# Prompt attention: the order of normalising, maxima, pair copies and last transposes

## The edit

VectorE's loop now normalises the previous double before it takes the next one's maximum; the key copies of double 7 stay behind that double's maximum. The pair copies, which stood ahead of the loop, are split: the forgetting-attention pairs after the first normalising, the two halves of the rotary rows in turns 3 and 4, each with a signal of its own (so the counts waited for become 3 and 4). TensorE turns the rotary queries ahead of the latent query matmuls, and ScalarE copies them in that order; the wait for the latent queries' copies moves from ahead of the prompt attention to ahead of the decode attention. In the loop's turn 8 the last transposes of probabilities come ahead of the values of the double before, and the turning of the cached latents goes behind both, on TensorE and ScalarE alike. No computation is added or left out.

```diff
--- before.py
+++ after.py
@@ -732,6 +732,13 @@
             for g in range(4):
                 latent_keys(g)
 
+            pe.wait_ge(qrope_ready, NT)
+            for c in range(2):
+                ps = open_bank(pe, ("qrT", c))
+                for t in range(NT):
+                    i = pe.transpose(ps[:, P * t:P * t + P], qrope[:, t, 4 * c:4 * c + 4, :], ident)
+                done(i, ("qrT", c))
+
             for g in range(4):
                 pe.wait_ge(free(("qn", g)), count(("qn", g)))
             for c in range(2):
@@ -743,12 +750,6 @@
                                g == 0, g == 3)
                         if g == 3:
                             done(i, ("ql", odd, c))
-            pe.wait_ge(qrope_ready, NT)
-            for c in range(2):
-                ps = open_bank(pe, ("qrT", c))
-                for t in range(NT):
-                    i = pe.transpose(ps[:, P * t:P * t + P], qrope[:, t, 4 * c:4 * c + 4, :], ident)
-                done(i, ("qrT", c))
 
 
             def scores(u, unit):
@@ -846,15 +847,13 @@
                     if i < NU // 2:
                         double_scores(2 * i)
                     between_doubles(i)
-                    last = i == NU // 2
-                    if last:
-                        double_values(2 * i - 4)
-                        turn_latents(0)
                     if 1 <= i <= NU // 2:
                         for u in (2 * i - 2, 2 * i - 1):
                             turn(u, UNITS[u])
-                    if i >= 2 and not last:
+                    if i >= 2:
                         double_values(2 * i - 4)
+                    if i == NU // 2:
+                        turn_latents(0)
 
             def pipeline(units, u0, between=None):
                 n = len(units)
@@ -873,9 +872,6 @@
                 pe.wait_ge(free(("fkT", g)), count(("fkT", g)))
             for key in ["cumP", "krT", ("ckvT", 0), ("ckvT", 1), ("qrT", 0), ("qrT", 1)]:
                 pe.wait_ge(free(key), count(key))
-            for odd in range(2):
-                for c in range(2):
-                    pe.wait_ge(free(("ql", odd, c)), count(("ql", odd, c)))
             doubles()
 
 
@@ -885,7 +881,7 @@
                 for g in range(4):
                     pe.wait_ge(free(("skT", b, g)), count(("skT", b, g)))
                 if b == 0:
-                    pe.wait_ge(pairs_ready, 1)
+                    pe.wait_ge(pairs_ready, 3)
                 ps = open_bank(pe, ("sS", 2 * b))
                 for g in range(4):
                     i = mm(ps[32 * g:32 * g + 32, :], qpair[:, b, g, :], skT[b % 2][:, g, :], True, True)
@@ -953,6 +949,9 @@
 
             pe.wait_ge(free("cumS"), count("cumS"))
             pe.wait_ge(free("cumN"), count("cumN"))
+            for odd in range(2):
+                for c in range(2):
+                    pe.wait_ge(free(("ql", odd, c)), count(("ql", odd, c)))
             for b in range(NB + 1):
                 if b < NB:
                     sample_scores(b)
@@ -1062,7 +1061,7 @@
                 for hh in range(2):
                     pe.wait_ge(free(("cK", b, hh)), count(("cK", b, hh)))
                 if b == 0:
-                    pe.wait_ge(pairs_ready, 2)
+                    pe.wait_ge(pairs_ready, 4)
                 ps = open_bank(pe, ("cS", b))
                 for h in range(XH):
                     i = mm(ps[32 * h:32 * h + 32, 0:MEM], xpair[:, b, h, :], xkT[b % 2][:, h, :], True, True)
@@ -1647,17 +1646,20 @@
                 give(v.tensor_copy(qs[:, 0, :, odd::2, :].rearrange("p b h q -> p h b q"),
                                    ps[:, :].rearrange("p (h b q) -> p h b q", h=4, q=NQ)), ("ql", odd, 0))
 
-            dve.wait_ge(zeroed, 2)
-            dve.wait_ge(free(("fqT", 3)), count(("fqT", 3)))
-            dve.wait_ge(free(("qrT", 1)), count(("qrT", 1)))
-            for e in range(2):
-                v.tensor_copy(qpair[64 * e:64 * e + 64, :, :, NQ * e:NQ * e + NQ],
-                              fqT[64 * e:64 * e + 64, :, 256:384].rearrange("p g (b q) -> p b g q", q=NQ))
-            for e in range(4):
-                for c in range(2):
+            def fox_pairs():
+                dve.wait_ge(zeroed, 2)
+                dve.wait_ge(free(("fqT", 3)), count(("fqT", 3)))
+                for e in range(2):
+                    last = v.tensor_copy(qpair[64 * e:64 * e + 64, :, :, NQ * e:NQ * e + NQ],
+                                         fqT[64 * e:64 * e + 64, :, 256:384].rearrange("p g (b q) -> p b g q", q=NQ))
+                last.then_inc(pairs_ready, 1)
+
+            def rotary_rows(c):
+                dve.wait_ge(free(("qrT", c)), count(("qrT", c)))
+                for e in range(4):
                     last = v.tensor_copy(qrS[0:ROPE, :, 4 * c + e, :],
                                          qrT[32 * e:32 * e + 32, c, 256:384].rearrange("p (b q) -> p b q", q=NQ))
-            last.then_inc(pairs_ready, 1)
+                last.then_inc(pairs_ready, 1)
 
             def part1(u, unit):
                 kind, t, hs = unit
@@ -1692,6 +1694,13 @@
                         part2(u0 + i - 1, units[i - 1])
 
             for i in range(NU // 2 + 1):
+                if i:
+                    for u in (2 * i - 2, 2 * i - 1):
+                        part2(u, UNITS[u])
+                if i == 1:
+                    fox_pairs()
+                if i in (3, 4):
+                    rotary_rows(i - 3)
                 if i < NU // 2:
                     for u in (2 * i, 2 * i + 1):
                         part1(u, UNITS[u])
@@ -1699,9 +1708,6 @@
                     dve.wait_ge(fk_written, 32)
                     for g in range(2):
                         copy_out(("skT", 0, g), skT[0][:, g, :])
-                if i:
-                    for u in (2 * i - 2, 2 * i - 1):
-                        part2(u, UNITS[u])
 
             def sample_part1(n):
                 b, u = n // 2, U_SAMPLE + n
@@ -2074,12 +2080,12 @@
                 copy_out(("fv", t, j), fv[:, t, 256 * j:256 * j + 256], 256)
 
             fox_values_out(0, 0)
+            for c in range(2):
+                copy_out(("qrT", c), qrT[:, c, :], TOK)
             for odd in range(2):
                 ps = take(("ql", odd, 1))
                 give(a.copy(qs[:, 1, :, odd::2, :].rearrange("p b h q -> p h b q"),
                             ps[:, :].rearrange("p (h b q) -> p h b q", h=4, q=NQ)), ("ql", odd, 1))
-            for c in range(2):
-                copy_out(("qrT", c), qrT[:, c, :], TOK)
 
             SCALES = {"fox": FOX_SCALE, "mla": MLA_SCALE, "mem": X_SCALE}
 
@@ -2152,17 +2158,14 @@
                 if i == 8:
                     act.wait_ge(fk_written, 32)
                     keys_out(0)
-                last = i == NU // 2
-                if last:
-                    for u in (2 * i - 4, 2 * i - 3):
-                        values_out(u, UNITS[u])
-                    latents_out(0)
                 if 1 <= i <= NU // 2:
                     for u in (2 * i - 2, 2 * i - 1):
                         probs_out(u, UNITS[u])
-                if i >= 2 and not last:
+                if i >= 2:
                     for u in (2 * i - 4, 2 * i - 3):
                         values_out(u, UNITS[u])
+                if i == NU // 2:
+                    latents_out(0)
 
             def sample_exps(n):
                 u = U_SAMPLE + n
```

## The computation

```python
def fox_attend(q, k, v, cum_q, cum_k, qpos, kpos):
    s = jnp.einsum('bqhd,bkhd->bhqk', q, k).astype(jnp.float32) * FOX_SCALE
    s = s + jnp.swapaxes(cum_q, 1, 2)[..., :, None] - jnp.swapaxes(cum_k, 1, 2)[..., None, :]
    mask = kpos[None, :] <= qpos[:, None]
    pr = jax.nn.softmax(jnp.where(mask, s, NEG_INF), axis=-1)
    return jnp.einsum('bhqk,bkhd->bqhd', pr.astype(v.dtype), v)

def mla_attend(q_lat, q_rope, ckv, krope, qpos, kpos):
    s = (jnp.einsum('bqhc,bkc->bhqk', q_lat, ckv) + jnp.einsum('bqhr,bkr->bhqk', q_rope, krope)).astype(jnp.float32) * MLA_SCALE
    mask = (kpos[None, :] // CHUNK) <= (qpos[:, None] // CHUNK)
    pr = jax.nn.softmax(jnp.where(mask, s, NEG_INF), axis=-1)
    return jnp.einsum('bhqk,bkc->bqhc', pr.astype(ckv.dtype), ckv)
```

## The kernel as it stood

| | |
|---|---|
| median of three runs | 1512.47 us |
| profiled execution, its own time | 1513.17 us |
| its span | 1511.3 us |
| TensorE busy | 1450.5 us (96%) |
| VectorE busy | 556.2 us (37%) |
| ScalarE busy | 312.2 us (21%) |
| chain that ended last | PE 80%, DMA 15%, DVE 2%, ACT 1% |
| DMA, mean | 320 GB/s; about 428 GB/s in the expert stage |
| TensorE's granted clock, mean | 0.986 |

### Profiler output for the unedited kernel

The page is one execution under the profiler, slowest core; times in us unless marked ns, Lnnn a source line. Parts: engine busy times, 40 slices in busy tenths (PEclk is TensorE's granted clock), DMA queues, the critical chain, the costliest instruction groups (busy, mean ns, idle before and its releaser), DMA issues.

```text
span 1511.3 us, 21890 instructions
## 1 busy us (share of the span) xinstructions
PE 1450.5 (96%) x8246; PEld 716.2 (47%) x8247; DVE 556.2 (37%) x1256; ACT 312.2 (21%) x676; POOL 45.9 (3%) x58
## 2 busy tenths in 40 slices
PE   8989899999999989999999999999999999999996
PEld 6857676655787653333333333333333333333332
DVE  4255544011212464343333423333433433334334
ACT  1225555210001442111111111111111111111111
POOL 0010100240000000000000000000000000000000
PEclk9999999999999979999999999999999999999998
DMA  9411476932431488999999999999999999999994
GB/s 289 131 69 71 97 242 221 304 120 75 130 122 56 161 330 364 428 427 428 429 429 428 428 429 428 428 428 391 430 428 427 430 428 429 426 429 429 430 425 201
DMA packets 81997, 483.48 MB, mean 320 GB/s; under 512 B 16080, under 2 KB 45040, under 8 KB 55328
## 3 DMA queue, kind: packets, MB, share of 16 engines
q1 hardware_dynamic: 67760, 471.78, 76.5%
q0 software_dynamic: 3168, 9.11, 2.6%
q10 hardware_dynamic: 11024, 1.96, 0.8%
HBM read 475.16 MB, written 4.65 MB: 317 GB/s over the span
## 4 chain that ended last, share of the span: by engine, by line
PE 80%; DMA 15%; DVE 2%; ACT 1%; issue 1%; SPq 0%; DVEq 0%; ACTq 0%
PE bank L530 74%; DMA ring<-in_w_gu 14%; PE bank L1274 1%; DMA ring<-in_cache_fox_k 1%; PE bank L677 1%; PE bank L1194 1%; DMA ring<-in_w_in 1%; PE bank L800 0%; PE bank L688 0%; PE bank L1057 0%; DVE small L1672 0%; PE bank L544 0%; PE bank L914 0%; DVE ring L1683 0%; DVE xr L1999 0%
## 5 line engine op out<-in xcount | busy, mean ns | idle before, releaser
L530 PE MATMUL bank<-ring,hT 128*64 128x512 f32 (+3 forms) x3648 | 808.1, 564 | 14.1 <-DMA ring<-in_w_gu 13.5
L530 PEld LDWEIGHTS bank<-ring,hT 128*64 128x64 f32 (+1 forms) x3648 | 302.7, 144 | 435.1 <-issue 388.3
L1957 DVE SCALAR_TENSOR_TENSOR xr<-bank,probTs,xr 128x512 f32<-128x512 f32 x198 | 139.2, 745 | 230.7 <-PE bank L530 230.7
L530 PE MATMUL bank<-hT,ring 128*128 128x384 f32 x384 | 124.4, 486 | 0.0
L2347 ACT ACTIVATE probTs<-hT 128x512 f32<-128x512 f32 x33 | 20.8, 629 | 412.0 <-DVE hT L1976 412.0
L1994 DVE TENSOR_TENSOR mlaT<-bank,foxT 128x512 f32<-128x512 f32 x33 | 22.8, 691 | 224.7 <-ACT foxT L2353 224.7
L530 PEld LDWEIGHTS bank<-hT,ring 128*128 128x128 f32 x384 | 72.8, 190 | 50.3 <-issue 0.2
L530 PE MATMUL bank<-ring 128*128 128x256 f32 (+7 forms) x434 | 86.2, 399 | 4.5 <-issue 2.7
L530 PE MATMUL bank<-foxT 64*128 64x512 bf16 x600 | 82.2, 380 | 0.8 <-ACT foxT L2353 0.8
L530 PEld LDWEIGHTS bank<-ring 128*128 128x128 f32 (+3 forms) x434 | 60.0, 173 | 20.2 <-issue 11.0
L2353 ACT CAST foxT<-bank 128x512 bf16<-128x512 f32 x33 | 19.3, 586 | 215.8 <-PE bank L530 215.8
(11 more groups left out here) (336 smaller groups left out, 1272.8 us busy)
## 6 DMA issues: line engine op xcount, KB each, us to landing
ring<-in_w_gu SPq DMA_DIRECT2D x128, 2048.0 KB, 24.0
ring<-in_w_down SPq DMA_DIRECT2D x64, 2048.0 KB, 26.3
ring<-in_w_in SPq DMA_DIRECT2D x14, 1024.0 KB, 10.6
ring<-in_cache_fox_k SPq DMA_DIRECT2D x8, 1024.0 KB, 4.9
ring<-in_cache_fox_v SPq DMA_DIRECT2D x8, 1024.0 KB, 8.0
ring<-in_cache_mla_ckv SPq DMA_DIRECT2D x8, 512.0 KB, 5.6
ring<-in_w_out SPq DMA_DIRECT2D x4, 1024.0 KB, 5.2
ring<-in_cache_mem_k SPq DMA_DIRECT2D x8, 512.0 KB, 3.3
```

The source lines that it names most:

```text
L530: return pe.matmul(o, l, r, start=start, stop=stop, skip_group_check=True)
L1957: v.scalar_tensor_tensor(x, sums[i % 2][:, :], gate_e[:, i // 2, e], x, ALU.mult, ALU.add).then_inc(shares_added, 1)
```

## Expected

The matrix engine was taken to set the pace between 100 and 175 us. Gains of 2.2 + 5.0 + 1 - 1 + 1.8 = 9.0 us, less half a microsecond for late loads, gave 1512.5 - 8.5 = 1504 us, range 1500 to 1510.

## On the chip

Run time went down by 1.0%.

The kernel after took 1497.24 us (median of four runs, 1497.14 to 1500.33) against 1512.47 us before (1508.71 to 1516.06): ratio 0.9899, interval 0.9882 to 0.9916, so 15.2 us less. A second comparison (experiment 5) gave 1498.36 us against 1511.94 us, ratio 0.9910 (0.9891 to 0.9930), 13.6 us less. The profiled execution of after took 1497.14 us, with a span of 1495.3 us.

What follows compares the result with a forecast made beforehand.

Steps and rivals of the forecast that it cites:

- The first gap: Matrix engine idle 2.3 us before the first scores; turning rotary queries first was to win 2.2 us.
- The last transposes: End of the prompt attention: transposes ahead of values and latent keys hide the last copy, winning 1.8 us.
- What was charged back: The last double's own chain ends 5.5 us after its scores, with about 4.4 us of filling work: 1 us lost.
- The copies for the paired decode queries: Pair copies, 2.3 us of VectorE, go into its idle time of about 3 us per double and cost nothing.
- the term for slow matmuls: Transposes starting before their second operand is ready, 1.92 us for eight against about 1.0, lose some 1 us more.
- the sum for the stretch: Gains between 100 and 175 us: 2.2 + 5.0 + 1 - 1 + 1.8 = 9.0 us.
- everything outside the stretch would slide forward whole: Later stages, one chain of matrix work and loads, move forward whole, less half a microsecond for late cache key loads.
- The forecast's fear: Expert or cache loads start no earlier, the gain is waited away later, 1511 us; within 0.3% had chance 0.19.

Runs made afterwards that it cites:

- experiment 5: The kernel after, run once more with nothing edited, against the kernel before: 1498.36 us against 1511.94 us, ratio 0.9910.

## Looking back

### Why the prediction was wrong in size

**What was forecast.** The reasoning was that the matrix engine (PE) stood idle for 9.1 us between 100 and 175 us for want of data from VectorE and ScalarE, and that the new order takes these waits away. It forecast 1504 us, a gain of 8.5 us, in a range of 1500 to 1510 us. The kernel took 1497.24 us, 15.2 us less than before, and 13.6 us less in a second comparison. The direction and the place were right; the size and the range were not.

**The main cause** is VectorE's order. Before, it took the next double's maximum (and once copied keys for 1.29 us) ahead of normalising the previous double, though that double's exponentials were long there. (A double is one of the eight groups of scores in the prompt attention.) With the normalising put first and nothing else changed, the kernel took 1506.33 us against 1511.5, and the stretch from the first values projection to the decode attention fell from 72.8 to 66.5 us, 6.3 of the 10.5 us that the whole change won there. The greater part of that is one wait, at double 7: put back alone into the kernel after, it was 3.7 us long again, the same stretch 4.8 us longer, and the kernel took 1500.63 us. The Trainium skill, TensorE: Matmul & The Clock Gate, in the table at its head, calls ScalarE's and VectorE's queues strict first-in first-out; the trace agrees, as the normalising stood behind the maximum and the copies until 161.59 us though its exponentials were summed by 154.42. The last exponential of that double on ScalarE, kernel before:

```profile
153.86 0.47 ACT L2096 ACTIVATE ring<-bank,small 128x256 f32<-128x256 f32 x1
154.22 0.20 ACT L2096 ACTIVATION_READ_ACCUMULATOR ring<-bank,small 128x1 f32 x1
```

**The first gap.** Turning and copying the rotary queries ahead of the latent ones was to win 2.2 of 2.3 us. Alone, together with the moved wait for the latent queries, it brought the first scores 2.4 us nearer, and the kernel took 1509.19 us against 1511.5. Right.

**The last transposes** ahead of the values were to hide a wait of 1.8 us. Alone they shortened the stretch by 1.7 us, and the kernel took 1508.25 us against 1511.5. Right.

**What was charged back** was 1 us, because the last double's maximum, key copies and normalising end later than the work that fills the time. It is there: 0.5 us of waiting for a bank that the exponentials free, which the forecast did not name, 0.3 us for the last normalised probabilities, and eight transposes that take 1.46 instead of 1.04 us, 1.2 us in all.

**The copies for the paired decode queries** on VectorE were to fill its idle time and cost nothing. With them back ahead of the loop the stretch is 62.3 us, as in the kernel after. Right, and it also means that spreading them was no part of the gain.

**The first step that failed** is the term for slow matmuls. The prediction put 1 us on them and took their length for operands arriving late; a fall of the clock behind a wait was put at nothing. Behind the 3.7 us wait the transposes took 1.92 us instead of 1.04, the values 1.12 instead of 0.66, and the keys 1.39 instead of 1.09, 1.6 us in all. In the kernel before:

```profile
162.33 1.92 PE L800 MATMUL bank<-con,ring 128*128 128x128 f32 x8 [3.68 <-DVE ring L1683]
164.18 1.12 PE L530 MATMUL bank<-probTs,ring 128*64 128x128 f32 x8
165.24 1.39 PE L677 MATMUL bank<-con,ring 128*128 128x128 f32 x8
```

```profile
155.00:160.00 5.00, 3.65 (x32) 1.00 0.89 282
160.00:165.00 5.00, 2.67 (x16) 0.75 0.49 56
165.00:170.00 5.00, 4.66 (x45) 0.91 0.49 157
```

The columns are the stretch in us, the matrix engine's busy time with its matmuls, the granted clock as a share of the full 2.4 GHz, the DMA share and GB/s. The engine idled 3.7 us and then ran at the lower level, 1.2 GHz: cut finer, the granted clock is 0.50 from 162.8 to 165.7 us. The Trainium skill, TensorE: Matmul & The Clock Gate, section "What's actually happening", says that the array's clock is gated by how busy it has recently been, which fits these rows.

Not all of the 1.6 us is the clock's. At full clock eight transposes whose two products also came 0.8 us apart took 1.46 us in the kernel after, so about 1.2 us is the clock and 0.4 us the late operand. Transposes elsewhere that waited for half of their data, at a granted clock of 1.00, add 0.9 us (0.97 for 0.60, 1.46 for 1.04 and 0.72 for 0.60). Late operands thus cost 1.3 us where 1 was forecast, and the clock 1.2 us where nothing was: 2.5 us where 1 was put. With 2.5 in its place the sum for the stretch is 9.0 + 1.5 = 10.5 us, and 72.8 - 62.3 = 10.5 us was measured. That the two agree to a tenth is in part luck: the first gap gave 0.2 us more than forecast, and the last double took 0.2 us more.

**The second step that failed** is that everything outside the stretch would slide forward whole, less half a microsecond for late loads. This is the step that took the time out of the range: 10.5 us alone would have given 1502 us. The forecast's fear, that the expert loads would eat up the gain later, did not come true: what follows the decode attention took 1239.7 us against 1239.1. In the two profiles the part ahead of it, whose matrix work the change doesn't touch, was 3.2 us shorter, and the decode attention 3.0 us shorter. Neither comes from the new order, as far as the traces tell. Ahead of the stretch, six other traces lie between 97.5 and 101.3 us whatever the order. The length there goes with the granted clock at 10 to 20 and at 80 to 90 us: 1.00 in both places in the 96.5 us of the profile of after, 0.83 in both in the 99.7 us of before. In the decode attention a repeat of the changed kernel had two late cache loads (4.0 us of waiting) and took 102.8 us, while the kernel before with only the rotary queries moved had none and took 96.8. A forecast from one trace takes such chances for fixed, and the range should have been wider for them.

**What stays open.** The stretch explains 10.5 of 13.6 to 15.2 us. The fastest run of all before was 1506.59 us and of after 1497.01, on different chips, 9.6 us apart; the medians lie further apart. An estimate from the traces says where to look. Take the shortest part ahead of the stretch and the shortest decode attention of any trace (96.5 and 96.8 us), each kernel's own stretch and rest, and the 1.8 us by which times exceed spans: that gives 1507 us for the kernel before and 1497 us for the kernel after. The medians of before lie 4.5 to 5.5 us above that, those of after 0.1 to 1.3 us. By this estimate the usual execution of the kernel before loses some 4 us to falls of the clock or late loads that the usual execution of after does not. A likely account is that an order with four waits has more falls of the clock: behind the 1.3 us wait one cost 2.9 us in one of three traces, behind a wait of 2.0 us for the last copied probabilities one cost about 3 us, and three traces of the changed order had none in the stretch. Fewer late cache loads would be another. Neither was isolated by a run of its own.

### What to carry to other kernels

On an in-order engine, look for finished input that waits behind work that nobody needs yet; the number to read is the time from the last exponential to the normalised product, here over 7 us. Price a wait of the matrix engine with the matmuls behind it, since they may run at the lower clock: a 3.7 us wait made its stretch 4.8 us longer here. And compare named stretches of several traces before calling a difference of the whole the change's: here 5.5 of 16.0 us lay outside it.

### What the runs showed of the hardware

- The granted clock fell to 0.50 behind all four waits of 3.7 us, but behind a wait of 1.3 us in one trace of three that had it. It fell behind the one wait of 2.0 us and stayed at 1.00 behind two of 1.8 us at the same place. All eight traces have a wait of 2.6 us near 82 us; between 80 and 90 us six of them show a mean clock of 0.83, and two (the first of the kernel after, and the one with double 7's normalising put back behind its maximum) show 1.00. The same idle time is thus not always followed by a fall.
- The eight loads of cached keys, 1 MB each, land in 4.7 to 5.3 us in one trace of the kernel after; in the repeat the slowest took 7.8 us. The two that came late there had been issued 5.7 us ahead of their first use, so a late load was a wait at once. What delays it was not found.
